# Stick-breaking attention: adding later key tiles on VectorE before the products with ones

## What was changed

Tiles `later`, `later_hi` and `later_lo` of 640 columns are new. VectorE forms in `later`, for key tiles 0 and 1, the sum of all later tiles' softplus values at each query (two copies and two additions). ScalarE rounds it, VectorE subtracts. On TensorE the triangles of tiles 1 and 3, which share a bank, become one product of 512 columns, and each key tile that has later ones gets one pair of products with ones.

```diff
-                for i in range(TT):
-                    o = z_of(3, i)
-                    for j in range(i, TT):
-                        lhs = tril_r if j == i else ones_r
-                        oj = o[:, P * (j - i):]
-                        n = T - P * j
-                        pe.matmul(oj, lhs[:, :], sp_hi[:, Z_OFF[j]:Z_OFF[j] + n], start=(j == i), stop=False)
-                        last = pe.matmul(oj, lhs[:, :], sp_lo[:, Z_OFF[j]:Z_OFF[j] + n],
-                                         start=False, stop=(j == TT - 1))
+                for b, at_, n in ((3, 0, 512), (4, 512, 512), (5, 1024, 256)):
+                    pe.matmul(bank[b][:, 0:n], tril_r[:, :], sp_hi[:, at_:at_ + n], start=True, stop=False)
+                    pe.matmul(bank[b][:, 0:n], tril_r[:, :], sp_lo[:, at_:at_ + n], start=False, stop=False)
+                for b, hi_, lo_, at_, n in ((3, later_hi, later_lo, 0, 384), (4, later_hi, later_lo, 384, 256),
+                                            (5, sp_hi, sp_lo, Z_OFF[3], P)):
+                    pe.matmul(bank[b][:, P:P + n], ones_r[:, :], hi_[:, at_:at_ + n], start=False, stop=False)
+                    last = pe.matmul(bank[b][:, P:P + n], ones_r[:, :], lo_[:, at_:at_ + n], start=False, stop=True)
...
             def softplus_hi(hd):
-                act.wait_ge(sb_sp, hd + 1)
+                act.wait_ge(sb_sp, 2 * hd + 1)
                 if hd > 0:
                     act.wait_ge(sb_c, hd)
                 act.activation(sp_hi[:, :], e_b[:, :], ACT.Copy).then_inc(sb_hi, 1)
+                act.wait_ge(sb_sp, 2 * hd + 2)
+                act.activation(later_hi[:, :], later[:, :], ACT.Copy).then_inc(sb_hi, 1)
...
                 STT(e_b[:, :], zb[hd % 2][:, :], 0.0, e_b[:, :], MAX, ADD).then_inc(sb_sp, 1)
+                dve.wait_ge(sb_sp, 2 * hd + 1)
+                sp_1, sp_2, sp_3 = (e_b[:, Z_OFF[i]:Z_OFF[i] + T - P * i] for i in (1, 2, 3))
+                dve.tensor_copy(later[:, 0:P], sp_1[:, 0:P])
+                dve.tensor_copy(later[:, 384:512], sp_2[:, 0:P])
+                step(TTO(later[:, 512:640], sp_2[:, P:256], sp_3, ADD))
+                TTO(later[:, P:384], sp_1[:, P:384], later[:, 384:640], ADD).then_inc(sb_sp, 1)
 
             def softplus_lo(hd):
-                dve.wait_ge(sb_hi, hd + 1)
-                TTO(sp_lo[:, :], e_b[:, :], sp_hi[:, :].bitcast(F32), SUB).then_inc(sb_lo, 1)
+                dve.wait_ge(sb_hi, 2 * hd + 1)
+                TTO(sp_lo[:, :], e_b[:, :], sp_hi[:, :].bitcast(F32), SUB)
+                dve.wait_ge(sb_hi, 2 * hd + 2)
+                TTO(later_lo[:, :], later[:, :], later_hi[:, :].bitcast(F32), SUB).then_inc(sb_lo, 1)
```

More of the change, by code:

```diff
@@ L164, in trunk @@
         w_b = at("w_b", 112, [P, 1280])
+        later = at("later", 141, [P, 640])
+        later_hi, later_lo = at("later_hi", 194.5, [P, 640], F32R), at("later_lo", 197, [P, 640], F32R)
         ones_r, tril_r = at("ones_r", 117, [P, P], F32R), at("tril_r", 117.5, [P, P], F32R)
```

## The program it belongs to

```python
valid = key_pos[None, :] < q_pos[:, None]
log_1m = jnp.where(valid, jax.nn.log_sigmoid(-z), 0.0)
between = lax.cumsum(log_1m, axis=3, reverse=True) - log_1m
wts = jnp.where(valid, jnp.exp(jax.nn.log_sigmoid(z) + between), 0.0)
return jnp.einsum('bhqk,bhkd->bhqd', wts, vh)
```

## The kernel as it stood

| what | value |
|---|---|
| median of 3 runs | 1381.69 us (1381.36 to 1382.22) |
| the profiled execution | 1378.0 us, span 1376.4 us |
| TensorE matmuls busy | 1318.1 us (96%) |
| VectorE busy | 710.2 us (52%) |
| ScalarE busy | 504.4 us (37%) |
| granted TensorE clock | 0.98 of full |

### Its profile

One profiled execution on the slowest core, in us unless ns is written; L12 is line 12 of the kernel. 1 busy time (PEld: TensorE's weight loads), 2 busy tenths in 40 slices (PEclk: granted clock), 3 DMA queues, 4 the chain that ended last, 5 costly groups with the idle time before them and its releaser, 6 DMA issues.

```text
span 1376.4 us, 18845 instructions
## 1 busy us (share of the span) xinstructions
PE 1318.1 (96%) x7511; PEld 1098.4 (80%) x7511; DVE 710.2 (52%) x796; ACT 504.4 (37%) x590; POOL 137.5 (10%) x225
## 2 busy tenths in 40 slices
PE   5899999899899999999999999999999999999997
PEld 3588888898778888888787888887778888888886
DVE  3789867476756633446636243345563333333353
ACT  6344642353422221222323276455432232222232
POOL 6007986000000000000000000000000000000000
PEclk9999999999899999999998999999999999999999
DMA  9484553306267642357422320211233323433122
GB/s 316 141 153 154 178 137 82 94 19 227 62 218 240 222 137 84 108 151 233 149 78 90 117 67 31 85 47 54 73 97 106 92 69 92 115 104 108 58 80 77
DMA packets 201547, 163.25 MB, mean 119 GB/s; under 512 B 25422, under 2 KB 191531, under 8 KB 199435
## 3 DMA queue, kind: packets, MB, share of 16 engines
q1 hardware_dynamic: 198256, 136.24, 34.3%
q0 software_dynamic: 2720, 25.99, 5.2%
q10 hardware_dynamic: 506, 0.12, 0.1%
HBM read 157.21 MB, written 4.19 MB: 117 GB/s over the span
## 4 chain that ended last, share of the span: by engine, by line
PE 88%; DVE 4%; ACT 2%; issue 2%; SPq 2%; DMA 1%; DVEq 0%; ACTq 0%
PE banks L487 26%; PE banks L489 25%; PE banks L488 25%; PE banks L783 2%; PE banks L1135 1%; PE banks L1108 1%; DMA ada_first<-in_ada_w_dram 1%; PE banks L493 1%; SPq L374 1%; PE banks L1126 1%; PE banks L1125 1%; SPq L348 1%; PE banks L831 1%; PE banks L773 1%; PE banks L705 0%
## 5 line engine op out<-in xcount | busy, mean ns | idle before, releaser
L487 PE MATMUL banks<-hn_hi,whi 128*128 128x512 f32 x992 | 393.4, 397 | 11.0 <-DVE hn_lo L1778 7.4
L489 PE MATMUL banks<-hn_hi,wlo 128*128 128x512 f32 x992 | 389.6, 393 | 0.0
L488 PE MATMUL banks<-hn_lo,whi 128*128 128x512 f32 x992 | 389.5, 393 | 0.0
L1756 DVE TENSOR_TENSOR wlo<-raw,whi 128x2048 fp32r<-128x2048 f32 (+3 forms) x110 | 234.0, 2129 | 124.3 <-ACT whi L1319 60.0
L1319 ACT ACTIVATE whi<-raw 128x2048 fp32r<-128x2048 f32 (+1 forms) x66 | 123.1, 1865 | 315.0 <-PE banks L489 314.8
L487 PEld LDWEIGHTS banks<-hn_hi,whi 128*128 128x128 f32 x992 | 188.7, 190 | 51.3 <-issue 11.7
L489 PEld LDWEIGHTS banks<-hn_hi,wlo 128*128 128x128 f32 x992 | 188.2, 190 | 39.8
L488 PEld LDWEIGHTS banks<-hn_lo,whi 128*128 128x128 f32 x992 | 188.9, 190 | 38.3
L487 PE MATMUL banks<-ff_hi,whi 128*128 128x512 f32 x416 | 165.7, 398 | 2.4 <-DVE ada_acc L2174 1.6
L489 PE MATMUL banks<-ff_hi,wlo 128*128 128x512 f32 x416 | 162.2, 390 | 0.0
L488 PE MATMUL banks<-ff_lo,whi 128*128 128x512 f32 x416 | 162.1, 390 | 0.0
(11 more groups left out here) (450 smaller groups left out, 1638.5 us busy)
## 6 DMA issues: line engine op xcount, KB each, us to landing
raw<-in_ffn_w_in_dram SPq DMA_DIRECT2D x88, 512.0 KB, 4.6
ada_in<-in_ada_w_dram POOLq DMA_DIRECT2D x16, 1536.0 KB, 6.3
ada_in<-in_ada_w_dram SPq DMA_DIRECT2D x24, 512.0 KB, 4.3
raw<-in_ffn_w_out_dram SPq DMA_DIRECT2D x32, 384.0 KB, 3.8
raw<-in_sb_w_in_dram SPq DMA_DIRECT2D x24, 512.0 KB, 4.1
raw<-in_hy_w_in_dram SPq DMA_DIRECT2D x20, 512.0 KB, 6.0
raw<-in_ffn_w_out_dram SPq DMA_DIRECT2D x32, 320.0 KB, 3.3
ada_first<-in_ada_w_dram SPq DMA_DIRECT2D x8, 1024.0 KB, 15.1
```

Of the source, the lines that this page charges most:

```text
L487: pe.matmul(o, lh, rh, start=first, stop=False)
L488: pe.matmul(o, lh, rl, start=False, stop=False)
L489: return pe.matmul(o, ll, rh, start=False, stop=last)
L1756: TTO(wlo[s][:, 0:width], raw[s][:, 0:width], whi[s][:, 0:width].bitcast(F32), SUB)\
```

## Expected

The prediction took TensorE to bound the kernel where the change acts, its saving met by waits for ScalarE and VectorE's chain. Heads 0 to 5 (+0.75 us) and the end (+2.2 us) summed to +2.95 us: 1384.6 us, range 1381.0 to 1387.2.

## On the chip

About level: a run takes 0.32% more time than it did.

The changed kernel took 1385.6 us (median of 8 runs, 1383.36 to 1387.04) beside 1381.53 us for the kernel before (8 runs): a ratio of 1.0032 over the runs, 95% interval 1.002 to 1.0044, or 4.4 us (2.8 to 6.1); the two medians lie 4.1 us apart. The profiled execution took 1383.36 us.

The account below looks back on a forecast made before the run.

Parts of the forecast that it names:

- The saving on TensorE: In each head's sums, fewer products with ones were to take 0.8 us a head off TensorE, 6.4 us in all.
- The price of the additions: On VectorE ahead of the split, the four new operations with their waits were to take about 1.15 us a head.
- The second split: The second subtraction, in the serial chain of ScalarE and VectorE, was to take 0.73 us a head.
- Heads 0 to 5 come out about even: Per pair, a wait of about 1.85 us for the weight split against 1.6 us saved: +0.75 us in three pairs.
- The chain at heads 6 and 7 grows by 3.0 us: ScalarE and VectorE's chain there was to grow by about 0.4 + 0.73 + 1.15 + 0.73 = 3.0 us.
- head 6's saving on TensorE: Claimed void, since TensorE already waits 1.42 us for the split of the logs at heads 6 and 7.
- The last sums give 0.8 us back: +2.2 us: At heads 6 and 7, the chain's 3.0 us less 0.8 us from the last sums were to leave +2.2 us.
- Slower by over 0.2%: Whole kernel: the forecast's outcome of a time more than 0.2% above the kernel before, chance 0.50.
- The other outcome that the forecast named: Small operations at half cost, weight split keeping slack: heads 0 to 5 keep 4.8 us, end loses 1.5 us; 1378.4 us.

## Looking back

### Why the prediction was right in direction and size, and where a step missed

The main cause of the slower time is the longer serial chain of ScalarE and VectorE at heads 6 and 7: the additions and the second split, one behind the other, ahead of the sums. It makes TensorE wait 4.00 us ahead of head 7's sums, where it had waited 1.42 us, and the clock is halved behind that wait. That stretch grew from 31.46 to 35.06 us, 3.60 of the 3.9 us by which the attention of heads 0 to 7 grew in the trace; with the change undone in these two heads alone it took 31.45 us again, and the kernel 1382.19 us, a ratio of 1.0008 (0.9998 to 1.0019) to the kernel before, where the whole change has 1.0032 (1.002 to 1.0044). Heads 0 to 5 are about as long as before (143.48 us for 143.16), since waits for a weight split eat what the fewer products save.

- **The saving on TensorE**, 0.8 us a head, was right: 1.89 us for a head's sums instead of 2.70. With the twelve products alone, and VectorE and ScalarE as before, the kernel ran at 0.9981 (0.997 to 0.9992) of its time.
- **The price of the additions** was set a little high: 1.15 us were given for the two copies and two additions with their waits, and they took 1.06 us, 0.94 us of work and some 0.12 us ahead of it. The second split was given as 0.73 us; it takes 0.82 us, of which 0.74 us lie behind the end of the first.
- **Heads 0 to 5 come out about even**: right. The saving of 6 x 0.81 = 4.86 us meets three waits for the weight split, 4.32 us together, and some 0.26 us more that each wait costs beside its idle time: +0.25 us by this sum, +0.32 us measured, +0.75 us predicted. The waits were given as 1.85 us each and are 1.32, 1.68 and 1.32 us. The additions are only half of that: with them moved behind the weight split the three waits still sum to 2.3 us, from the second split and from TensorE's earlier arrival.
- **The chain at heads 6 and 7 grows by 3.0 us**: right, 2.82 us from head 6's scores to head 7's sums, and right term by term. By the starts on VectorE head 6 brings 0.30 us ahead of its split and 0.73 us for the second split, head 7 another 1.06 and 0.73 us; 0.4, 0.73, 1.15 and 0.73 us were given. That head 6's saving on TensorE brings nothing there, as TensorE waits for the chain anyway, was right as well: with the products alone these two heads got only 0.79 us shorter, one head's worth.
- **"The last sums give 0.8 us back: +2.2 us"** is the step that failed. It took the products behind the wait at full speed; the forecast had no term for the clock. From head 7's sums to head 6's values they took 7.77 us. With the same twelve products at full clock (the kernel with the products alone) it was 6.19 us, so the half clock cost 1.58 us. With it the end is 2.82 - 0.80 + 1.58 = 3.60 us, as measured. With the additions and second splits but the old twenty products the same part took 8.56 us instead of 6.99, so the half clock cost 1.57 us there.

So the forecast of +2.95 us, 0.75 for heads 0 to 5 and 2.2 for heads 6 and 7, was 0.4 us too high on the first and 1.4 us too low on the second. That the time, +4.4 us with an interval of 2.8 to 6.1, came out near it is in part luck, as the two errors have opposite signs. "Slower by over 0.2%", with a chance of 0.50, is the measured side by the ratio, but the interval begins at 0.2% itself.

The other outcome that the forecast named, heads 0 to 5 keeping 4.8 us because the weight split has room, failed there: TensorE's own earlier arrival uses that room up. With the twelve products alone, nothing added on the other engines, the values' projection starts 0.05 us behind the end of the weight split (813.09), and the products around its start already step by 0.31 and 0.23 us where 0.23 and 0.12 us are usual. So 0.2 us of each pair's 1.6 us are lost, heads 0 to 5 get 4.26 us shorter and not 4.86, and of the 0.8 us by which TensorE comes earlier some 0.6 us was room.

### What to carry to other kernels

Before work is moved from a full engine to a half-idle one, follow the receiver's program order: here 0.94 us of additions stood ahead of a weight split that had some 0.6 us of room before TensorE needed it, and 0.74 us more in every head's chain. Price the change by stage, not by busy share: the same edit was about even where other products lay between and lost 3.6 us where TensorE was already waiting for that chain. Where a wait of TensorE grows, price the products behind it at both levels of the clock; the lower one costs time only where no later wait of TensorE takes it up.

### What the runs showed of the hardware

The clock behind a wait was not the same each time. It stayed at 1.00 behind waits of 1.42, 1.44 and 2.25 us ahead of head 7's sums, and went to 0.50 behind 2.36 us (the kernel with the additions behind the weight split), 3.17 and 4.00 us. But at head 6 the same wait for a residual left it at 1.00 in the changed kernel (1.88 us) and in the kernel with the additions alone (1.88 us), while in the kernel with the additions behind the weight split (1.87 us) it fell; the first line is a window of the changed kernel, the others are of that one:

```profile
944.00:946.00 2.00, 1.83 (x8) 1.56 (x9) 2.00 (x3) 1.98 (x3) 0.00 (x0) 1.00 0.00 0
...
942.00:944.00 2.00, 1.05 (x4) 0.90 (x5) 2.00 (x3) 2.00 (x3) 0.00 (x0) 0.88 0.00 0
944.00:946.00 2.00, 2.00 (x7) 1.51 (x6) 1.90 (x3) 1.42 (x2) 0.00 (x0) 0.50 0.00 0
946.00:948.00 2.00, 2.00 (x8) 1.62 (x7) 1.19 (x2) 1.42 (x2) 0.00 (x0) 0.76 0.00 0
...
958.00:960.00 2.00, 2.00 (x8) 1.71 (x7) 2.00 (x3) 0.00 (x0) 0.00 (x0) 0.50 0.05 9
```

The length of a wait alone does not tell here whether the clock falls behind it, and no run shows what decides. At half clock a product of 512 columns steps by 0.43 us, at full clock by 0.23 us. The Trainium skill's page "TensorE: Matmul & The Clock Gate" (section "Part 1: The HAM clock gate (the "warmup" mystery)") has a table of two states of this clock, 1.2 and 2.4 GHz; the products' steps agree. A share such as 0.76 is a window that holds both: in halves of 1 us it reads 0.53 and 1.00.
